# First tile of a hybrid decoder layer: k and q projected from x before its root, and the mixer's root moved ahead of the rounding of up weights

**Profiler page.** One profiled execution on the slowest core, in us unless ns is written; L12 is line 12 of the kernel. 1 busy time (PEld: TensorE's weight loads), 2 busy tenths in 40 slices (PEclk: granted clock), 3 DMA queues, 4 the chain that ended last, 5 costly groups with the idle time before them and its releaser, 6 DMA issues.

```text
span 2510.1 us, 39839 instructions
## 1 busy us (share of the span) xinstructions
PE 2490.6 (99%) x15848; PEld 2413.0 (96%) x15848; DVE 1560.7 (62%) x2522; ACT 1265.2 (50%) x1986; POOL 180.1 (7%) x523
## 2 busy tenths in 40 slices
PE   9999999999999999999999999999999999999999
PEld 8889999999999999999999999999999999999988
DVE  7668765656665454666545466654547664657875
ACT  5455554545444455444445454444555444556654
POOL 4201000100000010000001000000100000010000
PEclk9899999999999999999999999999999999999999
DMA  8554556554444656444465654446564434666565
GB/s 251 166 199 156 184 149 230 186 200 147 151 125 128 216 179 215 152 151 124 124 213 178 217 151 151 125 127 210 182 219 150 144 124 123 209 244 216 195 184 172
DMA packets 128249, 437.36 MB, mean 174 GB/s; under 512 B 13761, under 2 KB 23361, under 8 KB 127553
## 3 DMA queue, kind: packets, MB, share of 16 engines
q1 hardware_dynamic: 128064, 434.82, 53.5%
HBM read 403.48 MB, written 31.28 MB: 173 GB/s over the span
## 4 chain that ended last, share of the span: by engine, by line
PE 96%; DVE 2%; DMA 1%; ACT 1%; issue 0%; POOL 0%; SPq 0%; DVEq 0%; POOLq 0%; ACTq 0%
PE G L1781 27%; PE G L1782 27%; PE G L1783 27%; PE G L1773 3%; PE X L1833 2%; PE G L1771 2%; PE G L2084 1%; PE G L2085 1%; PE G L2086 1%; PE X L1891 1%; PE X L1777 1%; DMA stage<-in_w_o_units_dram 0%; DMA stage<-in_w_up_units_dram 0%; DVE w_lo L1212 0%; PE X L1897 0%
## 5 line engine op out<-in xcount | busy, mean ns | idle before, releaser
L1781 PE MATMUL G<-h_both,w_hi 128*128 128x384 f32 (+2 forms) x2896 | 949.3, 328 | 5.2 <-DVE w_lo L1212 2.0
L1783 PE MATMUL G<-h_both,w_hi 128*128 128x384 f32 (+2 forms) x2896 | 939.5, 324 | 0.0
L1782 PE MATMUL G<-h_both,w_lo 128*128 128x384 f32 (+2 forms) x2896 | 939.4, 324 | 0.0
L768 ACT ACTIVATE w_hi<-stage 128x1024 fp32r<-128x1024 f32 (+1 forms) x457 | 473.9, 1037 | 405.8 <-DMA stage<-in_w_up_units_dram 238.9
L1212 DVE TENSOR_TENSOR w_lo<-stage,w_hi 128x1024 fp32r<-128x1024 f32 (+1 forms) x457 | 546.6, 1196 | 116.9 <-ACT w_hi L768 116.3
L1781 PEld LDWEIGHTS G<-h_both,w_hi 128*128 128x128 f32 x2896 | 546.5, 189 | 13.0 <-DVE h_both L1467 3.5
L1782 PEld LDWEIGHTS G<-h_both,w_lo 128*128 128x128 f32 x2896 | 546.6, 189 | 2.4
L1783 PEld LDWEIGHTS G<-h_both,w_hi 128*128 128x128 f32 x2896 | 546.4, 189 | 0.0
L1781 PE MATMUL G<-y_both,w_hi 128*128 128x384 f32 (+1 forms) x880 | 291.5, 331 | 0.0
L1783 PE MATMUL G<-y_both,w_hi 128*128 128x384 f32 (+1 forms) x880 | 289.6, 329 | 0.0
L1782 PE MATMUL G<-y_both,w_lo 128*128 128x384 f32 (+1 forms) x880 | 289.5, 329 | 0.0
(11 more groups left out here) (255 smaller groups left out, 3091.5 us busy)
## 6 DMA issues: line engine op xcount, KB each, us to landing
stage<-in_w_up_units_dram SPq DMA_DIRECT2D x264, 512.0 KB, 3.6
w_lo<-kept_lo SPq DMA_DIRECT2D x145, 512.0 KB, 4.7
stage<-in_w_down_units_dram SPq DMA_DIRECT2D x96, 448.0 KB, 3.3
w_whole<-in_w_in_units_dram SPq DMA_DIRECT2D x72, 512.0 KB, 3.8
stage<-in_w_down_units_dram SPq DMA_DIRECT2D x48, 512.0 KB, 3.5
w_hi<-kept_hi SPq DMA_DIRECT2D x40, 512.0 KB, 3.6
w_whole<-in_w_gate_units_dram SPq DMA_DIRECT2D x33, 512.0 KB, 3.7
kept_lo<-w_lo SPq DMA_DIRECT2D x32, 512.0 KB, 5.1
```

Source lines behind the costliest of these rows:

```text
L768: act.activation(w_hi[s][:, 0:parts, :], whole[:, 0:parts, :], ACT.Copy).then_inc(hi_made, 1)
L1781: pe.matmul(ps[:, 0:w], l_hi, r_hi[:, 0:w], start=start, stop=False)
L1782: pe.matmul(ps[:, 0:w], l_lo, r_hi[:, 0:w], start=False, stop=False)
L1783: return pe.matmul(ps[:, 0:w], l_hi, r_lo[:, 0:w], start=False, stop=stop)
```

**Timings so far.**

| | us |
|---|---|
| median of 3 runs (lowest, highest) | 2511.11 (2510.43, 2512.27) |
| profiled execution, its own time | 2511.82 |
| span in its trace | 2510.1 |
| PE busy (share of the span) | 2490.6 (99%) |
| DVE busy | 1560.7 (62%) |
| ACT busy | 1265.2 (50%) |
| mean granted clock of TensorE | 0.996 of full speed |

**Computes.**

```python
h = rmsnorm(x, g_pre_mix)                      # x / rms(x) * gain, per token
z, q, k, v, glow, og = jnp.split(h @ w_in, SPLIT_IDX, axis=-1)
gk = jax.nn.log_sigmoid((glow @ w_gk2 + b_gk2).astype(jnp.float32)) / GLA_GATE_NORMALIZER
...
mix = jnp.concatenate([pool_out, gla_out], axis=-1) @ w_o
x = x + rmsnorm(mix, g_post_mix)
f, conv_new = conv_ffn(rmsnorm(x, g_pre_ffn), conv_buf, w_up, w_conv, b_conv, w_down)
```

**Patch.** In the first tile, k and q are multiplied from `x * gain`, split into two halves without the root, and the result is multiplied by the root when it leaves PSUM, on VectorE instead of ScalarE. The gate's low-rank product also runs on raw x, with weights multiplied by the gain, and is normalised when it leaves PSUM. h itself is needed only from v on: its first four blocks are made before the gate, the others between the first units. The first loads are issued in another order. At the start of the first `up` units, the last square is added, and the root taken, before later `up` weights are rounded and split; those splits move into the loop over blocks. The other tiles are unchanged.

```diff
         h_first = at("h_first", [P, KD, 256 + NS], A_at)
+        raw_hi = at("raw_hi", [P, KD, 256 + NS], out_at, F32R)
+        raw_lo = at("raw_lo", [P, KD, 256 + NS], out_at + 4 * KD * (256 + NS), F32R)
+        assert out_at + 2 * 4 * KD * (256 + NS) <= A_at
...
-            def load_first_x():
-                for a in range(KD // 2):
-                    two = slice(2 * a, 2 * a + 2)
-                    sp.dma_start(xr[0][:, two, 0:width(0)], of_tile(x_feat, 0, KD)[:, two, :]).then_inc(first_x_loaded[a], 16)
-
-            load_first_x()
+            def load_first_x(a):
+                two = slice(2 * a, 2 * a + 2)
+                sp.dma_start(xr[0][:, two, 0:width(0)], of_tile(x_feat, 0, KD)[:, two, :]).then_inc(first_x_loaded[a], 16)
+
+            load_first_x(0)
+            load_first_x(1)
+            sp.dma_start(const[:, 0:C_GK], packed[:, 0:C_GK]).then_inc(const_loaded, 16)
+            load_first_x(2)
             load_unit(0)
-            sp.dma_start(const[:, 0:C_GK], packed[:, 0:C_GK]).then_inc(const_loaded, 16)
+            load_first_x(3)
             load_unit(1)
...
             load_unit(2)
+            for n in range(3, SLOTS):
+                load_unit(n)
             sp.dma_start(z_in[:, :], z_feat[:, :]).then_inc(states_loaded, 16)
             sp.dma_start(g_state[:, :, :, :], g_feat[:, :, :, :]).then_inc(states_loaded, 16)
-            for n in range(3, SLOTS):
-                load_unit(n)
-            for b in range(2):
-                sg = state_gla[0].rearrange("b (d h) k v -> h k b d v", h=2)[b]
-                sp.dma_start(S_s[head_rows(b), :, :, :], sg).then_inc(s_loaded, 16)
...
                 t, kind, m = UNITS[n]
+                if (kind, m) == ("in", 9) and t == 0:
+                    for b in range(2):
+                        sg = state_gla[0].rearrange("b (d h) k v -> h k b d v", h=2)[b]
+                        sp.dma_start(S_s[head_rows(b), :, :, :], sg).then_inc(s_loaded, 16)
                 if (kind, m) == ("down", 20) and t < LAST:
...
-                if t:
-                    pool.wait_ge(*tick((t - 1, "down", 3 * KD - 1)))
+                pool.wait_ge(*tick((t - 1, "down", 3 * KD - 1) if t else (0, "in", 3)))
                 for n in range(4):
...
             def square_x(t, m):
-                x = xr[t % 2][:, m, :]
                 if t:
...
                     act.wait_ge(first_x_loaded[m // 2], 16)
-                square(x, sq_x, total_x, t, m, x_squared, x_added)
+                square(xr[t % 2][:, m, :], sq_x, total_x, t, m, x_squared, x_added)
+
+            def raw_split(m):
+                act.wait_ge(first_x_loaded[m // 2], 16)
+                act.wait_ge(const_loaded, 16)
+                act.activation(raw_hi[:, m, :], xr[0][:, m, 0:width(0)], ACT.Copy,
+                               scale=gains[:, 0, m:m + 1]).then_inc(raw_hi_made, 1)
...
                         copy_v(t, c)
+                    return
+                if t == 0 and m < 4:
                     return
...
             act.preload_act_table_set(LN_EXP)
-            for m in range(KD):
+            for m in range(4):
                 square_x(0, m)
+            raw_split(0)
+            raw_split(1)
+            for m in range(4, KD):
+                square_x(0, m)
+            make_hi(0)
+            raw_split(2)
+            raw_split(3)
             act.wait_ge(built, 4)
             root_x(0)
-            make_hi(0)
-            for m in range(KD):
+            raw_split(4)
+            raw_split(5)
+            make_hi(1)
+            raw_split(6)
+            raw_split(7)
+            make_hi(2)
+            for m in range(4):
                 h_split(0, m)
-                if m == 1:
-                    make_hi(1)
-            make_hi(2)
-            copy_glow(0)
...
                     finish(n - 1)
-                rounds_last = kind == "ple" or (kind, m) == ("gate", 0) and t < LAST or (kind, m, t) == ("o", 0, 0)
+                rounds_last = (kind == "ple" or (kind, m) == ("gate", 0) and t < LAST or (kind, m, t) == ("o", 0, 0)
+                               or (kind, m, t) == ("up", 0, 0))
                 if not rounds_last:
...
                         decay_gate(0)
+                    if t == 0 and 2 <= m <= 3:
+                        h_split(0, 2 * m)
+                        h_split(0, 2 * m + 1)
                     if m == 1 and t:
...
                             root_o(t)
-                            make_hi(n + 3)
                             for k in range(KD):
+                                if k in (2, 5):
+                                    make_hi(n + 1 + (k + 1) // 3)
                                 f_split(t, k)
...
+            def raw_rest(m):
+                dve.wait_ge(raw_hi_made, m + 1)
+                dve.scalar_tensor_tensor(raw_lo[:, m, :], xr[0][:, m, 0:width(0)], gains[:, 0, m:m + 1],
+                                         exact(raw_hi[:, m, :]), ALU.mult, ALU.subtract).then_inc(raw_lo_made, 1)
+
+            def scale_glow_weights():
+                dve.wait_ge(tables_loaded, 16)
+                dve.wait_ge(const_loaded, 16)
+                dve.tensor_tensor(w_glow_raw[:, :, :], w_glow, gains[:, 0, :].unsqueeze(2).broadcast_to([P, KD, 32]),
+                                  ALU.mult).then_inc(glow_weights_scaled, 1)
+
+            def norm_glow():
+                dve.wait_ge(*x_rooted.at(0))
+                dve.wait_ge(*glow_made.at(0))
+                dve.tensor_tensor(glow_s[:, 0:width(0)], X[3][:, 0:width(0)], rms_x[:, 0:width(0)],
+                                  ALU.mult).then_inc(first_glow_copied, 1)
+
+            def evacuate_raw(m):
+                w = width(0)
+                b, _n = out_bank((0, "in", m))
+                dve.wait_ge(*x_rooted.at(0))
+                dve.wait_ge(*tick((0, "in", m)))
+                if m < 2:
+                    last = dve.tensor_tensor(kT[:, m, 0:w], G[b][:, 0:w], rms_x[:, 0:w], ALU.mult)
+                else:
+                    last = dve.scalar_tensor_tensor(qT[:, m - 2, 0:w], G[b][:, 0:w], KDIM ** -0.5, rms_x[:, 0:w],
+                                                    ALU.mult, ALU.mult)
+                last.then_inc(emptied[b], 1)
+
+            def two_h(m):
+                norm_x(0, m)
+                norm_x(0, m + 1)
+                h_rest(0, m)
+                h_rest(0, m + 1)
+
             def least_gate(t):
...
-            for m in range(1, KD):
+            for m in range(1, 4):
                 add_x(0, m)
-            dve.wait_ge(const_loaded, 16)
-            norm_x(0, 0)
-            for m in range(1, KD + 1):
-                if m < KD:
-                    norm_x(0, m)
-                if m in (1, 3):
-                    make_lo(m // 2)
-                h_rest(0, m - 1)
+            raw_rest(0)
+            raw_rest(1)
+            for m in range(4, KD):
+                add_x(0, m)
+            make_lo(0)
+            for m in range(2, 6):
+                raw_rest(m)
+            make_lo(1)
+            scale_glow_weights()
+            raw_rest(6)
+            raw_rest(7)
+            two_h(0)
+            two_h(2)
             for n, (t, kind, m) in enumerate(UNITS):
+                if (t, kind, m) == (0, "up", 0):
+                    add_o(t, KD - 1)
                 make_lo(n + 1)
                 if kind == "in":
+                    if t == 0 and m == 0:
+                        norm_glow()
                     if t == 0 and m == 1:
                         make_lo(n + 2)
+                        evacuate_raw(0)
+                        least_gate(0)
+                        dve.wait_ge(built, 9)
+                        sum_gate(0)
+                        evacuate_raw(1)
+                    if t == 0 and 2 <= m <= 4:
+                        if m > 2:
+                            evacuate_raw(m - 1)
+                        if m < 4:
+                            make_lo(n + 2)
+                            two_h(2 * m)
+                    if t == 0 and m == 5:
+                        scale_pool_rows()
+                    if t == 0 and m == 6:
                         dve.wait_ge(built, BUILT)
-                        least_gate(0)
-                        sum_gate(0)
-                        scale_pool_rows()
                     if m == 0 and t:
...
                         else:
-                            add_o(t, KD - 1)
-                            make_lo(n + 2)
                             for k in range(KD + 1):
+                                if k == 5:
+                                    make_lo(n + 2)
                                 if k < KD:
...
             def make_glow(t):
-                take(3, glow_copied.at(t))
+                take(3, glow_copied.at(t) if t else (first_glow_copied, 1))
                 for k in range(KD):
...
                 j = k % 4
-                pe.wait_ge(*h_made.at(t, k))
-                return pe.matmul(X[3][32 * j:32 * j + 32, 0:width(t)], w_glow[:, k, :],
```

(33 more changed lines are left out.)

**Predicted.** The prediction took TensorE, 99% busy, to bound the kernel. It summed 1.7 us lost before the diagonal and 0.8 us gained at up to +0.9 us, forecasting 2512.0 us, range 2507.0 to 2516.5.

**Effect.** About level: a run takes 0.2% more time than it did.

The changed kernel takes 2515.39 us (median of 20 executions, 2511.74 to 2519.37), the kernel before 2510.44 us in the same runs. The ratio is 1.002, with a 95% interval of 1.0013 to 1.0026: 4.95 us more, just inside the bound of 0.2%, which the interval straddles, and clear of noise. One execution of the kernel before, at 3872 us, was slow and stays out of the ratio.

A forecast was written before the change was run, and what follows sets the result against it.

The forecast's parts named there:

- The start: First tile's beginning: the low-rank gate runs inside k, saving its 1.26 us and its copy's wait, 1.9 us in all.
- the bank of v's last piece: First tile, v: VectorE's fourth evacuation frees this bank near 38.4 us, TensorE wants it at 34.3, about 4 us stall.
- the diagonal was to begin: First tile, the product behind v: begins near 43.6 us instead of 41.88, 1.7 us lost.
- Up: First up units: the wait of 1.89 us before the first block nearly goes, a rest enters the loop; 0.8 us gained.
- The sum: Whole kernel: +0.9 us, 2512.0 us, no change within the bound; chance of staying within 0.2% 0.74.
- score operands that come late: Strongest way to slower: VectorE stays behind, four more microseconds, 2516.5 us; chance of slower by over 0.2% 0.12.
- the sum of the start: First tile up to the diagonal: about 4 us of stall against 1.9 us saved, booked as 1.7 us lost.

The follow-up runs named there:

- first trace: The changed kernel, no further edit: the trace of its first profiled execution, which took 2512.86 us.
- second and third: The changed kernel, unaltered: two more executions with their traces, on another chip, 2517.14 and 2517.32 us.
- eight traces: One of the kernel before, three of the changed kernel, one each with start alone, up alone, wait filled, early evacuation: 2504.3 to 2517.3 us.

**Why the changed kernel is 0.2% slower, and where the prediction stood.**

The main cause is that q's second half leaves its PSUM bank too late. VectorE, which took over the evacuation of k and q, first makes a weight rest (the low part of a weight), four steps on h and one step on the gate's sums (`gap`) behind the evacuation of q's first half, 4.2 us in all, and v's last piece needs the bank of the second. TensorE waits 3.1 us, and its granted clock then falls from 2.4 to 1.2 GHz for over 3 us. With the second half evacuated right behind the first, and nothing else altered, the kernel took 2509.3 us instead of 2515.4: the whole loss of 4.95 us went, and no change against before remained that could be measured (ratio 0.9985 to 1.0003). By TensorE's timeline the diagonal, the next product behind v, then began at 39.2 us instead of 44.4; in the kernel before it began at 41.7. (The chain of waits, from which the figures below are read, puts it 0.2 us later.)

- **The start was to save 1.9 us (the gate's product inside k, no wait for its copy).** Right in kind, too small: v begins at 30.39 us, where it began at 33.47, 3.1 us sooner. The last x landed later than before but sooner than estimated (squared at 9.1 us, not 10.2), and the first weight was rounded at 9.8 us, not at 11.2.
- **VectorE was to free the bank of v's last piece near 38.4 us, against a need at 34.3: 4 us of stall.** Right in kind, too large at this piece: VectorE's second evacuation of q ends at 37.1 us, TensorE could have gone on at 33.96, and it started at 37.21. Those 3.25 us, with 0.7 at the piece before, which was not foreseen, are 3.9 us.
- **So the diagonal was to begin near 43.6 us, 1.7 later than before.** It begins at 44.52, 2.6 later. The sum had a slip: a stall of 4.1 less a gain of 1.9 is a loss of 2.2 us, not 1.7. And the term that it lacked is the clock: the nine matmuls that ran behind the wait at the lower level took 3.64 us instead of 2.1. With 20 idle matmuls in the wait the clock stayed at full speed, v's last piece started 1.05 us later than without them, and the diagonal still came 0.5 us sooner; the median fell by 3.6 us, to 2511.8. The Trainium skill's "TensorE: Matmul & The Clock Gate", section "What's actually happening", says that a gate sets the array's clock by how busy the engine has recently been; the traces agree (0.67 and 0.50 behind the wait, 1.00 with the wait filled or removed).
- **Up was to give 0.8 us.** Right in the trace: the waits of 1.9 and 1.0 us there became 0.7 and 0.6, with a new one of 0.9 in the middle of the loop, where the weight rest stands, so that 0.7 us were gained. With the change at up alone the kernel took 2509.3 us, 1.2 less than before, which its interval (0.9986 to 1.0004) does not separate from none; with the change at the start alone it took 2516.7.
- **The sum was +0.9 us, 2512.0; measured were +4.95, 2515.4.** The time lies in the range and, by 0.07 us, inside the bound of 0.2%; the ratio's interval (1.0013 to 1.0026) reaches over that bound, so this hit is in part luck. So is the range: its upper end, 2516.5, stood for score operands that come late (four more microseconds, which make 2516.0), and they did not: the diagonal followed v without a wait. The step that failed is the sum of the start, where a wait on the engine that bounds the kernel was booked at its own length. The lost clock adds 1.6 us in v.

Open: v's waits of 3.9 us and the 1.6 us of clock, less the 3.1 us of the earlier start, make 2.4 of the 5 us, and up gives 0.7 back; some 3 us are not found in the first tile's start. Nor does the clock's 1.6 us show in the total of the first traces: from 20 to 182 us they lost about as much at half clock before (6.4 us) as after (6.5), as the kernel before lost 1.7 us near 64 to 70 us, where the changed kernel's first trace lost none. Executions of the changed kernel range over 7.6 us. Beside the clock, two of its three traces show 0.7 and 1.1 us more of waiting for `w_o` weights than the first, and 1.7 and 2.0 us more in the last tile; these two were taken on another chip. All three show a wait of 1.1 to 1.3 us on TensorE near 2210 us that nothing in the profile releases, and the trace of the kernel before has none there. It is 0.65 us with the start changed alone and 0.4 with the early evacuation, and it is missing where the wait in v was filled, which has the changed start too. What causes it, and whether the late evacuation does, was not tried.

**What to carry to other kernels.**

When an evacuation moves to another engine, find its place in that engine's queue, and ask which later matmul needs the bank: here one line moved ahead of 4.2 us of other work was worth 6.1 us. Price a wait on a saturated TensorE at its length, and where it is as long as this one (3.1 us) add the matmuls that run at the lower clock behind it, here 1.6 us. And take several traces before a difference of 0.2% is explained from one: the first trace here showed 1 us of a loss of 5.

**What was not expected of the hardware.**

The clock falls to half also in a stretch in which TensorE shows no wait at all: in the kernel before from 64 to 70 us (0.90, 0.50 and 0.74 in stretches of 2 us, with PE busy for all of it), behind many small matmuls of the scores:

```profile
64.00:66.00 2.00, 2.00 (x24) 1.78 (x23) 1.35 (x7) 0.16 (x1) 0.00 (x0) 0.90 0.93 303
66.00:68.00 2.00, 2.00 (x9) 2.00 (x9) 2.00 (x7) 0.38 (x1) 0.00 (x0) 0.50 0.38 150
68.00:70.00 2.00, 2.00 (x12) 2.00 (x11) 0.72 (x1) 0.99 (x2) 0.00 (x0) 0.74 0.00 0
```

Where it falls differs from one execution of the same kernel to another: the changed kernel's first trace has none there, its second and third do. Over the eight traces the time at half clock from 20 to 182 us, behind waits and without them, would cost 1.7 to 8.2 us, counted as TensorE's busy time times the share of its clock that was not granted. That spread is wider than what the change moves.

That count can be too high. Between 540 and 560 us, where TensorE waits for weight rests and VectorE is busy 4.9 of every 5 us in the kernel before, six traces show one more stretch at half clock; the second and third of the changed kernel show none. Yet from the second tile's diagonal to the third's all eight take 441.5 to 441.6 us: the two traces at full clock wait 5.2 us in this tile for weight rests, the others 3.9 to 4.1. Here VectorE set the pace, and the lower clock cost nothing.
